# The weighted values of the stick phase, moved behind the first half of the gates' share

**Profile.** How to read it: one execution, slowest core, us unless ns; L and a number is a source line. 1 busy time by engine, 2 the same in 40 slices (tenths; PEclk the granted TensorE clock), 3 DMA queues, 4 the chain that set the end, 5 groups by cost and what they waited for, 6 DMA issues and landing times. The chain is left out here.

```text
span 3235.6 us, 51355 instructions
## 1 busy us (share of the span) xinstructions
PE 2956.5 (91%) x20267; PEld 2412.3 (75%) x20267; DVE 1491.9 (46%) x2137; ACT 1054.9 (33%) x1929; POOL 1124.1 (35%) x996
## 2 busy tenths in 40 slices
PE   5899999999978999899989999899959955999798
PEld 5788888888867888677767776677747734977687
DVE  7322221000015676667756775677646603433333
ACT  5441111111113444344433443344347712100221
POOL 4332321111114444445434454445425502433100
PEclk8999999999989999999989999999979957999899
DMA  6443432212254546554585456554455515544543
GB/s 206 174 150 116 141 106 72 74 67 73 69 169 143 162 153 201 204 179 159 168 261 173 152 171 212 178 172 153 160 151 167 164 32 150 188 169 156 170 146 105
DMA packets 404507, 486.81 MB, mean 150 GB/s; under 512 B 29616, under 2 KB 263728, under 8 KB 403920
## 3 DMA queue, kind: packets, MB, share of 16 engines
q1 hardware_dynamic: 362688, 361.10, 35.7%
q0 software_dynamic: 34704, 110.26, 9.3%
q10 hardware_dynamic: 6912, 12.59, 1.1%
HBM read 360.26 MB, written 123.60 MB: 150 GB/s over the span
## 5 line engine op out<-in xcount | busy, mean ns | idle before, releaser
L401 PE MATMUL prj_bank<-hidden_hi,w_hi 128*128 128x512 f32 (+2 forms) x1360 | 490.8, 361 | 13.4 <-DVE w_lo L464 13.4
L403 PE MATMUL prj_bank<-hidden_hi,w_lo 128*128 128x512 f32 (+2 forms) x1360 | 486.9, 358 | 0.0
L402 PE MATMUL prj_bank<-hidden_lo,w_hi 128*128 128x512 f32 (+2 forms) x1360 | 486.5, 358 | 0.0
L1114 POOL TENSOR_TENSOR stk_beta<-stk_beta,stk_left 128x1024 f32<-128x1024 f32 (+4 forms) x160 | 276.1, 1726 | 574.9 <-DVE stk_left L1031 574.9
L823 PE MATMUL stk_g_bank<-hidden_hi,w_hi 128*128 128x512 f32 (+2 forms) x928 | 377.9, 407 | 25.5 <-ACT stk_g_out L951 13.5
L825 PE MATMUL stk_g_bank<-hidden_hi,w_lo 128*128 128x512 f32 (+2 forms) x928 | 339.8, 366 | 0.0
L824 PE MATMUL stk_g_bank<-hidden_lo,w_hi 128*128 128x512 f32 (+2 forms) x928 | 338.5, 365 | 0.0
L977 ACT ACTIVATE stk_beta<-stk_z 128x1024 f32<-128x1024 f32 (+2 forms) x224 | 181.1, 808 | 388.6 <-PE stk_z L868 189.7
L1078 DVE COPY stk_a_t<-stk_turn_bank 128x512 f32<-128x512 f32 (+4 forms) x456 | 230.4, 546 | 151.5 <-PE stk_turn_bank L895 149.8
L401 PEld LDWEIGHTS prj_bank<-hidden_hi,w_hi 128*128 128x128 f32 x1360 | 256.8, 189 | 44.9 <-DVE w_lo L464 13.6
L403 PEld LDWEIGHTS prj_bank<-hidden_hi,w_lo 128*128 128x128 f32 x1360 | 256.6, 189 | 32.4
(11 more groups left out here) (262 smaller groups left out, 5563.0 us busy)
## 6 DMA issues: line engine op xcount, KB each, us to landing
stk_kd<-in_cache_sb_k SPq DMA_DIRECT2D x64, 1024.0 KB, 6.2
stk_vd<-in_cache_sb_v SPq DMA_DIRECT2D x64, 1024.0 KB, 6.9
w_raw<-in_w_in SPq DMA_DIRECT2D x112, 512.0 KB, 3.9
scratch_zT<-stk_g_out POOLq DMA_DIRECT2D x72, 256.0 KB, 2.3
mrg_gate<-scratch_zT SPq DMA_DIRECT2D x24, 768.0 KB, 4.4
scratch_zT<-prj_z POOLq DMA_DIRECT2D x48, 256.0 KB, 2.3
prj_w<-in_w_in SPq DMA_DIRECT2D x18, 512.0 KB, 3.8
mrg_u_raw<-scratch_uT SPq DMA_DIRECT2D x9, 1024.0 KB, 9.4
```

The costliest lines, as they stand in the source:

```text
L401: pe.matmul(out, w_hi[u][:, k, :], hi[:, k, :], start=k == 0, stop=False)
L402: pe.matmul(out, w_hi[u][:, k, :], lo[:, k, :], start=False, stop=False)
L403: last = pe.matmul(out, w_lo[u][:, k, :], hi[:, k, :], start=False, stop=k == KC - 1)
L1114: pool.tensor_tensor(bt, bt, left[prompts.index(n) % 2][:, :, 1:keys + 1], ALU.mult).then_inc(a_done, 1)
```

**Starting point.**

| what | value |
| --- | --- |
| median time of 3 runs | 3232.47 us |
| profiled execution, its span | 3237.56 us, 3235.6 us |
| TensorE busy in the span | 2956.5 us (91%) |
| VectorE, ScalarE, GpSimd busy | 46%, 33%, 35% |
| 1400 to 1430 us: TensorE, VectorE, ScalarE, GpSimd busy | 30.00, 23.20, 12.84, 12.53 us |
| the same stretch: granted clock of TensorE | 1.00 |
| TensorE waiting for cached values (`stk_vd`) | 6.8 us, 3 times |

**Computes.**

```python
def stick_breaking(q, k, v, q_pos, k_pos):
    d = q.shape[-1]
    z = jnp.einsum('bqhd,bshd->bhqs', q, k).astype(jnp.float32) * (d ** -0.5)
    causal = (k_pos[None, :] < q_pos[:, None])[None, None]
    log_beta = jax.nn.log_sigmoid(z)
    log_rest = jnp.where(causal, jax.nn.log_sigmoid(-z), 0.0)
    suffix = lax.cumsum(log_rest, axis=3, reverse=True) - log_rest
    A = jnp.where(causal, jnp.exp(log_beta + suffix), 0.0)
    return jnp.einsum('bhqs,bshd->bqhd', A.astype(v.dtype), v)
```

**Patch.** In each step of TensorE's program the weighted values of unit s - 5 are issued after the first half of the turn of the keys and the first half of the gates' share, directly before the turn of the weights of unit s - 3. No other engine's program changes.

```diff
             for s in range(N + LAG_O):
                 if s < N:
                     scores(s)
+                turn_k(s + 1, 0)
+                gates_part(s, 0)
                 if s >= LAG_O:
                     add_o(s - LAG_O)
-                turn_k(s + 1, 0)
-                gates_part(s, 0)
                 if 0 <= s - LAG_T < N:
                     turn_a(s - LAG_T)
                 turn_k(s + 1, 1)
                 gates_part(s, 1)
```

**Predicted.** TensorE was taken to set the stick phase's pace (30.00 of 30.00 us busy). Added key-copy waits of 13.3 us a round, 53 in four, against a few microseconds of cached-value waits, gave 3282 us, range 3245 to 3310.

**Outcome.** New time over old: 1.0176, so slower.

The kernel became slower: 3290.12 us (median of 4 runs, 3282.88 to 3293.11) against 3231.36 us on the same chip, a ratio of 1.0176 (95% interval 1.0156 to 1.0196), 58.8 us. The profiled execution took 3291.19 us with a span of 3289.2 us, at the same granted clock as before (0.956 of full speed against 0.955).

A forecast was written before the change was run, and what follows sets the result against it.

The forecast's parts named there:

- the wait that it named: Stick phase, 64 steps ahead of cached key blocks: TensorE's second key-turn half waits for VectorE's copy, behind taking the weighted values.
- The sum: Waits for the key copy over 16 key blocks a round: 13.3 us a round, 53 in four.
- wide, no end: Wide unit turned, no query tile ending: four transposes cover 0.44 us, TensorE waits some 0.22; seven a round, 1.5 us.
- cached block, no end: Cached block turned, no query tile ending: eight transposes cover 0.88 us, the wait is put at 2.0 us for three a round.
- new keys, no end: New key block's unit turned, no query tile ending: one a round, wait put at 1.0 us.
- wide, end: Wide unit turned where a query tile ends, VectorE multiplying by the gate first: three a round, 4.5 us of wait.
- cached block, end: Cached block turned where a query tile ends, VectorE multiplying by the gate first: one a round, 1.95 us of wait.
- new keys, end: New key block's unit turned where a query tile ends, gate product first: one a round, 2.3 us of wait.
- the chain: VectorE after the values' start: 0.12 us to taking the sum, 0.29 for it, 0.69 for the key copy, 1.10 together.
- The other side: Earlier key turn ends half of TensorE's 37.3 us idle ahead of key turns, copies staying hidden: 3214 us; faster 0.10.
- The small gain put against the sum: TensorE's waits for the cached values, which have longer to land: a few microseconds set against the 53.

**Why the prediction was right, and where its sum was not.**

**The main cause is the wait that it named.** The prediction said that TensorE's second half of the key turn would come to wait for VectorE's copy of the first half, because VectorE takes the weighted values before it copies and these values are now issued later. That is what happened. With VectorE's copy put ahead of that taking and nothing else altered, the changed kernel went from 3290.1 to 3243.9 us, 46.3 us of the 58.8. The same edit on the kernel before gave 8.1 us (3230.8 to 3222.7), so 38.2 us are the change's own, about 29 of them at this very place in the traces. With the values moved only in the 64 steps ahead of a key block, the kernel took 3269.0 us where the kernel before took 3230.8. In the trace the wait is a row: TensorE's idle time ahead of the key turns that this copy ended grew from 14.8 to 34.9 us.

**The time was right, 3290.1 us for 3282, but partly by two errors of opposite sign.** The sum had 53 us for this wait, in the 64 steps ahead of a key block, and nothing else that costs. Between the two traces, the gap from the last transpose of the turn of the weights to the second key turn, start to start and summed over these steps, grew from 23.3 to 52.0 us, by 28.7 (the idle time, 20.1 us more, counts only from the modelled end of that transpose). So 53 were 24 too many, and some 30 us of other cost were left out. The terms, as the mean beyond the gap of a step without a wait (0.109 us):

| unit whose weights are turned, and whether a query tile ends | steps | put down, us | before, us | after, us |
| --- | --- | --- | --- | --- |
| wide, no end | 28 | 0.22 | 0.00 | 0.14 |
| cached block, no end | 12 | 0.66 | 0.01 | 0.54 |
| new keys, no end | 4 | 1.0 | 0.00 | 0.95 |
| wide, end | 12 | 1.5 | 0.00 | 1.16 |
| cached block, end | 4 | 1.95 | 1.96 | 2.48 |
| new keys, end | 4 | 2.3 | 2.06 | 1.73 |

Two things failed. In the last two rows the wait was there before: 16.1 us in eight steps, which the sum counted as new. They could have been read from the kernel before, where VectorE's key copy ended 14.8 us of TensorE's idle time. And the chain was shorter than taken. The copy starts right behind the taking, 0.21 us after its start, not 0.29 (1423.78 to 1423.99). The product with the gate, which VectorE does ahead of the copy where a tile ends, was put down at its mean of 1.294 us; it has a mean of 0.859 us in the kernel after:

```profile
L1062 DVE TENSOR_TENSOR stk_gate<-stk_o_sum,stk_gate 128x128 f32<-128x128 f32 x61 | 52.4, 859 | 3.1
```

That mean is no price, but a mixture, as GpSimd's rows beside it show. Before, 21 of the 64 products took 0.291 to 0.293 us. The other 43 took 0.56 to 3.0 us, and each of them ended 0.14 to 0.16 us behind the end of a product or difference on GpSimd that ran at the same time. After, 36 are long, in the same way. One and the same product, before and after:

```profile
1724.83 2.99 DVE L1062 TENSOR_TENSOR stk_gate<-stk_o_sum,stk_gate 128x128 f32<-128x128 f32 x1
1725.25 2.42 POOL L1099 TENSOR_TENSOR w_lo<-w_raw,w_hi 128x1024 fp32r<-128x1024 f32 x1
```

```profile
1751.90 2.41 POOL L1099 TENSOR_TENSOR w_lo<-w_raw,w_hi 128x1024 fp32r<-128x1024 f32 x1
1755.32 0.29 DVE L1062 TENSOR_TENSOR stk_gate<-stk_o_sum,stk_gate 128x128 f32<-128x128 f32 x1
```

In the 20 steps of the last three rows of the table its mean went from 1.73 to 0.93 us: the change also set the product at other moments against GpSimd's work.

**What the sum left out.** With the key copy put ahead of the taking on both sides, moved values still cost 21.2 us (3243.9 against 3222.7 us). About 20 us lie in the 131 steps that have gates' work between the two places of the values and whose scores end in a part of TensorE's array (64 rows or 32 columns): 0.15 us each, by the median, against 0.016 where the scores end on the full array. The old order went from full array to scores, values and back, three changes of shape; the new one sets full-array work between scores and values, four. In one such step weight loads stand idle 0.35, 0.37 and 0.20 us at the three borders before, and 0.35, 0.36, 0.35 and 0.20 us at the four after. The Trainium skill states (TensorEngine Tiling (Array Packing), section Key Properties): "Changing tiling mode (not just tile) drains the TensorE". The trace agrees, with these idle times.

The totals do not show the shapes as cleanly. With VectorE's key copy first and the values moved only in the steps whose scores end in a part of the array, the kernel took 3236.9 us, 14.2 us more instead of 20; in its profile the steps concerned are 20.1 us longer, but waits for the gates' bank, which ScalarE empties, shrank by 9.2 us. Moved only in the others it took 3228.7 us, 6.0 more, with 4.6 us more of such waits. The times of single steps, not the totals, carry the shapes.

The third term is this wait for the gates' bank: 13.5 us before, 23.9 after the change. It lies between 9.8 and 27.6 us in the eight kernels that were profiled, and why it varies so stays open. The balance between the two traces is then 28.7 us for the key copy, about 20 for the shapes, 10.4 for the gates' bank, and 6.3 less for the cached values: some 53 of the 56.2 us by which the stick phase grew.

**The other side.** The strongest way to a gain, as the prediction saw it, had the earlier key turn end half of the 37.3 us of idle time ahead of key turns, with the copies staying hidden. The copies did not stay hidden; that idle time became 57.3 us. The small gain put against the sum did come: TensorE's wait for the cached values fell from 6.8 to 0.5 us:

```profile
PE stk_o_bank L921 <- DMA stk_vd<-in_cache_sb_v: 0.5, 1, 0.5
```

**What to carry to other kernels.**

When work is moved on one engine, follow its result into the program of the engine that takes it, and look at what stands behind that taking: an instruction there may hold up something the first engine needs soon. Count the changes of array shape in a step before and after, and price them by the time of steps that differ in nothing else: here 0.15 us for one more change, less than the 0.35 us that the weight loads stand idle at it. Do not price an instruction by its mean before it is known what runs beside it. And subtract from each new wait what the trace already has in that place; its own rows name it.

**What was not expected of the hardware.**

- One more change between array shapes in a step cost 0.15 us here, in 131 steps, though the matmuls are the same; in the step shown, the weights of the next matmul are not loaded ahead across such a border (idle 0.20 to 0.37 us).
- VectorE's product of 128 x 128 with the gate, both operands in SBUF, took 0.29 us, or, beside a product or difference of GpSimd, until 0.14 to 0.16 us behind the end of that, up to 3.0 us. In all eight traces each of the longer ones ends so. Its mean is therefore 1.294 us before, 0.859 after, and 0.809 in the changed kernel with VectorE's key copy first. In the traces before and after, VectorE's sums of the same size that take one operand from PSUM did not lengthen beside the same work (at most 0.294 us). No run moved GpSimd's work to try whether it is the cause.

```profile
L1062 DVE TENSOR_TENSOR stk_gate<-stk_o_sum,stk_gate 128x128 f32<-128x128 f32 x61 | 49.4, 809 | 3.1
```
